# Rotary query products of two heads side by side in two column tiles of 64

## The edit

The heads are taken in pairs. For each pair, the two products of 128 rows come first, one after the other, as before. Then the two rotary products are issued with their matmuls in turn: the first head's in the columns 0 to 63 of the array and rows 0 to 63 of a bank, the second head's in columns 64 to 127 and rows 64 to 127 of the same bank. That bank is 2 or 3, in turn by pair. ScalarE evacuates the second head from rows 64 to 127 to partitions 0 to 63 of `QPE`. The order of the four products of a pair is now 128, 128, 64, 64 rows, and a ring place is given back when its head's rotary product is done, so both places of a pair come back at its end.

```diff
 def uses_with(n):
     if n < N_KVUP:
-        return M_QUP + 2 * (n - N_QUP) + 2
+        return M_QUP + 4 * ((n - N_QUP) // 2) + 3 + (n - N_QUP) % 2
...
             pe.wait_ge(s_cn, 10)
-            for h in range(8):
-                n, m = N_QUP + h, M_QUP + 2 * h
-                weights(pe, n)
-                w = ring[:, n % 4, 0:6 * 192].rearrange("p (k n) -> p k n", k=6)
-                dense(pe, m, [(128, SEQ, w[:, k, 0:128], CQKV[:, k, META:T], k == 0, k == 5) for k in range(6)])
-                dense(pe, m + 1, [(64, SEQ, w[:, k, 128:192], CQKV[:, k, META:T], k == 0, k == 5)
-                                  for k in range(6)])
+            for p in range(4):
+                both = []
+                for j in range(2):
+                    n, m = N_QUP + 2 * p + j, M_QUP + 4 * p + j
+                    weights(pe, n)
+                    both.append(ring[:, n % 4, 0:6 * 192].rearrange("p (k n) -> p k n", k=6))
+                    dense(pe, m, [(128, SEQ, both[j][:, k, 0:128], CQKV[:, k, META:T], k == 0, k == 5) for k in range(6)])
+                for k in range(6):
+                    for j in range(2):
+                        mm = pe.matmul(psum[2 + p % 2][64 * j:64 * j + 64, 0:SEQ], both[j][:, k, 128:192], CQKV[:, k, META:T],
+                                       start=k == 0, stop=k == 5, tile_position=(0, 64 * j), skip_group_check=True)
+                        if k == 5:
+                            mm.then_inc(pdone, 1)
...
-            act.activation(dst, psum[m % 2 if bank is None else bank][0:rows, 0:cols], func, **kw).then_inc(pev, 1)
+            act.activation(dst, psum[m % 2 if bank is None else bank][rows if isinstance(rows, slice) else slice(0, rows), 0:cols],
+                           func, **kw).then_inc(pev, 1)
...
-            for h in range(8):
-                evac(act, M_QUP + 2 * h, QN[:, h, :], cols=SEQ)
-                evac(act, M_QUP + 2 * h + 1, QPE[0:64, h, :], rows=64, cols=SEQ)
+            for p in range(4):
+                for j in range(2):
+                    evac(act, M_QUP + 4 * p + j, QN[:, 2 * p + j, :], cols=SEQ)
+                for j in range(2):
+                    evac(act, M_QUP + 4 * p + 2 + j, QPE[0:64, 2 * p + j, :], rows=slice(64 * j, 64 * j + 64), cols=SEQ, bank=2 + p % 2)
```

## The computation

```python
MLA_HEADS, MLA_Q_LORA, MLA_D_NOPE, MLA_D_ROPE = 8, 768, 128, 64
q = (rmsnorm(cq, q_norm) @ w_q_up).reshape(B, T, H, MLA_D_NOPE + MLA_D_ROPE)
q_nope, q_pe = q[..., :MLA_D_NOPE], rotary(q[..., MLA_D_NOPE:], cos, sin)
...
s = (jnp.einsum('bqhd,bkhd->bhqk', qn, k_nope)
     + jnp.einsum('bqhd,bkd->bhqk', qr, k_rope)) * scale
```

## Baseline

| | before |
|---|---|
| median of 3 runs | 2327.99 us (2325.54 to 2331.61) |
| profiled execution: its own time | 2330.68 us |
| profiled execution: span of the trace | 2328.9 us |
| mean granted TensorE clock | 0.936 |
| TensorE matmul busy | 1945.7 us (84%) |
| VectorE busy | 875.9 us (38%) |
| ScalarE busy | 436.4 us (19%) |
| chain that ended last, by engine | PE 55%, DMA 27%, SPq 11% |
| query products | from 271.4 us of the span, 8 heads |

### Its profile

How to read it: one execution, slowest core, us unless ns; L and a number is a source line. 1 busy time by engine, 2 the same in 40 slices (tenths; PEclk the granted TensorE clock), 3 DMA queues, 4 the chain that set the end, 5 groups by cost and what they waited for, 6 DMA issues and landing times.

```text
span 2328.9 us, 41179 instructions
## 1 busy us (share of the span) xinstructions
PE 1945.7 (84%) x17382; PEld 1402.9 (60%) x17382; DVE 875.9 (38%) x1373; ACT 436.4 (19%) x869; POOL 166.3 (7%) x170
## 2 busy tenths in 40 slices
PE   7999999989999999999999987666666666666665
PEld 6999867768777888778899963222222222222221
DVE  5566553175237649012634442222112222222222
ACT  3100012630222200112434431101010101010101
POOL 0000000001000111211465000000000000000000
PEclk9999999999999999999999989888888888888887
DMA  6556443335323445433675859999999999999997
GB/s 185 146 163 174 129 139 91 91 91 147 109 73 111 145 148 163 130 94 91 187 242 167 314 226 420 422 422 422 422 422 422 422 422 422 422 422 422 422 423 293
DMA packets 357922, 592.66 MB, mean 254 GB/s; under 512 B 19040, under 2 KB 304224, under 8 KB 307600
## 3 DMA queue, kind: packets, MB, share of 16 engines
q1 hardware_dynamic: 334912, 566.17, 65.6%
q10 hardware_dynamic: 21616, 21.29, 2.7%
q0 software_dynamic: 1280, 3.54, 0.6%
HBM read 587.10 MB, written 3.87 MB: 254 GB/s over the span
## 4 chain that ended last, share of the span: by engine, by line
PE 55%; DMA 27%; SPq 11%; DVE 3%; issue 2%; ACT 1%; DVEq 1%; ACTq 0%
PE bank L2035 27%; DMA arena<-in_e_down 24%; PE bank L2057 10%; SPq L1634 9%; PE bank L1062 4%; PE bank L409 3%; DMA arena<-in_e_up 2%; SPq L1641 1%; PE bank L1744 1%; PE bank L1717 1%; PE bank L2069 1%; DMA arena<-in_w_in 1%; DVE arena L1368 1%; PE bank L1692 0%; PE bank L980 0%
## 5 line engine op out<-in xcount | busy, mean ns | idle before, releaser
L2035 PE MATMUL bank<-arena 128*128 128x256 f32 (+5 forms) x2560 | 581.1, 386 | 4.4 <-issue 4.4
L2035 PEld LDWEIGHTS bank<-arena 128*128 128x128 f32 (+3 forms) x2560 | 478.1, 189 | 95.8 <-issue 19.1
L1717 PE MATMUL bank<-arena 128*32 128x256 f32 x4096 | 322.4, 484 | 224.4 <-DMA arena<-in_e_up 224.4
L1717 PEld LDWEIGHTS bank<-arena 128*32 128x32 f32 x4096 | 163.3, 138 | 406.0 <-issue 226.7
L1931 DVE TENSOR_TENSOR arena<-arena,bank 128x512 f32<-128x512 f32 x264 | 169.7, 684 | 577.2 <-PE bank L1692 564.5
L2197 ACT ACTIVATE arena<-bank 128x256 f32<-128x256 f32 (+6 forms) x211 | 81.8, 388 | 837.7 <-PE bank L2035 552.0
L1744 PE MATMUL bank<-arena 128*32 128x512 f32 x1024 | 128.4, 623 | 67.2 <-DMA arena<-in_e_down 53.6
L2057 PE MATMUL bank<-tokens_upper,weights_upper 128*128 128x272 f32 (+2 forms) x592 | 171.8, 290 | 0.7 <-ACT arena L2197 0.7
L2057 PE MATMUL bank<-tokens_lower,weights_upper 128*128 128x272 f32 (+2 forms) x592 | 171.2, 289 | 0.0
L2057 PE MATMUL bank<-tokens_upper,weights_lower 128*128 128x272 f32 (+2 forms) x592 | 170.4, 288 | 0.0
L2035 PE MATMUL bank<-parts_at 128*128 128x256 f32 x1152 | 136.7, 281 | 4.0 <-issue 2.9
(11 more groups left out here) (381 smaller groups left out, 1811.4 us busy)
## 6 DMA issues: line engine op xcount, KB each, us to landing
arena<-in_e_gate SPq DMA_DIRECT2D x128, 1024.0 KB, 27.4
arena<-in_e_up SPq DMA_DIRECT2D x128, 1024.0 KB, 27.5
arena<-in_e_down SPq DMA_DIRECT2D x64, 2048.0 KB, 30.3
arena<-in_w_in SPq DMA_DIRECT2D x116, 1024.0 KB, 5.3
arena<-in_w_branch SPq DMA_DIRECT2D x24, 1024.0 KB, 5.3
arena<-in_w_out ACTq DMA_DIRECT2D x16, 1024.0 KB, 6.4
arena<-in_w_q_up SPq DMA_DIRECT2D x8, 576.0 KB, 3.9
arena<-in_w_kv_up SPq DMA_DIRECT2D x4, 1024.0 KB, 5.0
```

Of the source, the lines that this page charges most:

```text
L1717: mm = pe.matmul(psum[2][32 * q:32 * q + 32, 0:256], XGT[:, b, jj, 32 * m:32 * m + 32], w[:, k // 4, :, k % 4, 128 * q:128 * q + 128], sta ...
L2035: mm = pe.matmul(psum[m % 2][0:rows, 0:cols], lhs, rhs, start=first, stop=last)
```

## Measured

New time over old: 0.9944, so faster.

| | before | after |
|---|---|---|
| median | 2328.41 us (4 runs, 2325.54 to 2331.61) | 2316.02 us (4 runs, 2312.36 to 2322.77) |
| ratio to before | | 0.9944, interval 0.9927 to 0.9962 |
| profiled execution: its own time | 2330.68 us | 2322.77 us |
| profiled execution: span | 2328.9 us | 2321.0 us |
| mean granted clock | 0.936 | 0.934 |

The ratio stands for 13.0 us less (8.8 to 17.0). The profiled execution of the changed kernel was the slowest of its four and shows 7.9 us less of span. So the span of one execution can't say what the change is worth; the changed stage can.

The account below looks back on a forecast made before the run. The prediction took TensorE alone to bound the kernel where the change acts. From 2328.0 us, 11.1 us saved and 2.4 us of new waits gave 2319.3 us; it predicted 2319.5 us, between 2315.5 and 2326.5.

Parts of the forecast that it names:

- TensorE bounds this stage: Where the change acts TensorE alone is the limit; a product ends every 2.76 us, with 128 rows or 64.
- Half of the rotary products' 22.1 us goes: Eight rotary products take 22.1 us; in pairs side by side they take half, if two column tiles stream together: 11.1 us saved.
- 2.4 us come back: The product behind each rotary pair waits for the evacuation of the pair's first: 0.6 us lost at four places.
- The ring of weights: Both ring places of a pair come back together, but a pair still takes about 8.9 us, leaving the loads their time.
- The rival: Weight loads of two tiles don't overlap; if matmuls also take turns, 2330.4 us. No change within 0.3% was given 0.33.
- The sum: For the whole kernel, 2328.0 - 11.1 + 2.4 = 2319.3 us.
- nearly all to reach the end: Stages behind the change start when TensorE gets to them, so nearly all of the gain should show in the kernel's time.
- the range: The predicted time of the whole kernel lies between 2315.5 and 2326.5 us.
- the likeliest time: The single time predicted for the whole kernel, 2319.5 us.

## Afterwards

### Why the prediction held in its mechanism and missed with its range

The main cause of the measured outcome is that two column tiles of 64 stream together. The stage between the last evacuation ahead of the query products and the last one of keys and values took 80.65 us before the change and 71.32 us with it. The eight rotary products took 22.1 us of TensorE's time one after the other and take 4 x 2.79 = 11.2 us in pairs. With everything of the change kept except the second column tile, the kernel took 0.9999 of the time before (0.9984 to 1.0014), a pair's rotary part 5.32 us instead of 2.79 us, and the stage 79.96 us: of the 9.33 us, 8.64 us need the second tile.

- TensorE bounds this stage, matmul behind matmul, and a rotary product of 64 rows costs as much as one of 128: right. Evacuations stood 2.74 and 2.78 us apart before the change, and the stage followed TensorE's time in every kernel.
- Half of the rotary products' 22.1 us goes, 11.1 us: right in kind, 0.6 us too small. Without the new waits the stage is 80.65 - 68.95 = 11.7 us shorter. The forecast took every product at 2.76 us, and left out that the order changes too. Two products of 128 rows in a row are 2.59 us apart, but 2.74 to 2.78 us where 64 columns follow 128 or the other way round, 0.15 to 0.19 us for each change. A pair now has one product's time less and changes width twice instead of four times: 2.59 + 0.34 = 2.93 us, 11.7 us in four pairs. The Trainium skill says in "TensorEngine Tiling (Array Packing)", under Key Properties, that a change of tiling mode drains TensorE; the 0.15 to 0.19 us a change here agree in direction.
- 2.4 us come back, since the product behind a pair waits for the evacuation of a rotary product that ended only just before: right. With that wait moved to the bank that is really written, the stage fell by 2.37 us.
- The ring of weights is not in the way, though both places of a pair come back together: right. With that wait moved, the chain that ended last ran on TensorE alone through the pairs.
- The rival, that the weight loads of the two tiles don't overlap (0.27 us for two passes) or that their matmuls take turns too (nothing gained): refuted for matmuls that alternate. Two passes side by side take 2.79 / 12 = 0.23 us, and 96 loads, 13.2 us in sum, cover 6.5 us.
- The rival is true in part for matmuls that don't alternate. With the six matmuls of one head ahead of the six of the other, in the same two tiles, a pair's rotary products took 4.52 us, and the kernel 0.9984 of the time before (0.9967 to 1.0002). The Trainium skill, in "TensorE: Matmul & The Clock Gate", Part 3, has matmuls start and end strictly in program order. Here the second tile's first pass started beside the ninth of the first tile's twelve, 0.64 us before the twelfth, so three passes that were issued ahead of it had not started. The measurement decides.
- The sum, 8.7 us less, against 9.33 us in the stage: short by 0.6 us, the size of the changes of width that it left out.
- What failed is the last step, from the stage to the whole: "nearly all to reach the end", with 2315.5 us as the lower end of the range, 12.5 us less than before. More than the stage's gain was measured. The median, 2316.02 us, lies just inside that range; the ratio, 0.9944 of 2328.41 us, gives 2315.4 us, just outside it, and 13.0 us less than before (8.8 to 17.0). Measured again, the same kernel was 10.7 us faster (7.0 to 14.4), with a median of 2319.84 us.
- The term mis-sized there is the scatter of executions, for which the range left 4 us below the likeliest time. 24 runs of the kernel before lie between 2321.63 and 2335.93 us at a mean granted clock between 0.940 and 0.933, in the main the faster ones at the higher clock. The changed kernel's four first runs were 2312.36 and 2313.81 us at 0.938, 2318.23 us at 0.935 and 2322.77 us at 0.934.
- Both intervals hold the 9.33 us of the stage, so the 3.7 us beyond it in the first figure need no cause in the change. What made them stays open. Two traces of the same changed kernel differ by 4.0 us between the stage and the experts' loads, so scatter alone can be as large. The mean clock does not account for them: compared at equal clock with the 24 runs by a fitted line, an estimate with a standard error of about 1 us, the four first runs, taken at another time, are still 12.0 us faster, and the seven taken beside those 24 are 9.6 us faster.

### What to carry to other kernels

Here a product that filled only half of the array's columns cost the full time, so two of them with the same moving operand belong in two column tiles, and their matmuls must alternate: one group behind the other saved 0.8 us of 5.32 us a pair, in turn they saved 2.5 us. Look then at the wait behind the pair: both end together, so an evacuation that used to be hidden stands on the path until the wait names the bank that is really reused. Judge such a change by its own stage in the trace, here 9.3 us shorter and the same to 0.01 us in two executions, and give a forecast of the whole a range as wide as the executions scatter.

### What the runs showed of the hardware

- Two column tiles overlap nearly fully in float32, weight loads included: 24 passes in 2.79 us, with 96 loads of 137 ns each (13.2 us) covering 6.5 us, where 24 passes in one tile take 5.32 us.
- The order of issue decides: alternating 2.79 us, one tile's six matmuls behind the other's 4.52 us, both in one tile 5.32 us a pair.
- A second tile's matmuls ran ahead of three passes of the first tile's that were issued earlier: the first started at 288.47 us, the last of the first tile's at 289.11 us.
- A change between 128 and 64 columns costs 0.15 to 0.19 us: products are 2.74 and 2.78 us apart with one, 2.59 us without.
- In the changed kernel the granted clock fell in the attention (0.88 and 0.79 in two windows of 15 us) in one execution and stayed at 1.00 in the same windows in another, where it fell to 0.77 further on, with TensorE busy 14.55 of 15 us in each of these windows; two z products took 9.1 us instead of 7.2 us for it.
